# Four PSUM banks renamed at the start of a hybrid attention stage

## The chip, the cores and the metric

The kernel runs on one core of one Trainium2 chip. The metric is device microseconds (us) of one execution. One execution was profiled; its time and its span (first to last instruction) are given beside the runs that were timed without a profile.

The core's engines run side by side, each through its own list of instructions in order: PE (matrix products; PEld is its weight load), DVE, ACT and POOL (element-wise work), and SP, which issues the DMA transfers. They wait for each other through semaphores. PE writes its products into PSUM, eight banks of 128 partitions x 512 f32 values; DVE and ACT read them out.

## The reference, cut to what matters

Two transformer layers (latent attention, then differential attention, each with a convolutional feed-forward part) are followed by one hybrid layer, and the change is in that one:

```python
def hybrid_layer(x, g_mix, w_in, w_proj_a, w_proj_b, w_out, g_ffn, ...):
    h = rms_norm_2(x, g_mix)
    qa, ka, va, qb, kb, vb, qi, ki, wi, ga, gb = jnp.split(h @ w_in, SPLIT_POINTS, axis=-1)
    qa, ka, qb, kb, qi, ki = rope(...)             # each by heads of 64
    o_a = moba_attend(qa, ka, va)                  # 8 heads; causal at 256 tokens
    o_b = dsa_attend(qb, kb, vb, qi, ki, wi)       # 8 "sparse" heads: top 64 keys by an index score
    mixed = sigmoid(ga) * (o_a @ w_proj_a) + sigmoid(gb) * (o_b @ w_proj_b)
    x = x + mixed @ w_out
    x = x + hier_moe(rms_norm_2(x, g_ffn), ...)    # 32 experts, 2 for each token
    return x
```

There are 256 tokens, the width is 1024, and `w_in` gives 512 columns to each of qa, ka, va, qb, kb, vb and 2 x 1024 to the gates ga and gb.

## The kernel before, in words

**Products.** f32 operands are split into a high and a low part, and a product is three matmuls (lines 649 to 651: high x high, high x low, low x high). ACT makes the high part of a weight piece (line 1281), POOL the low part (line 611); a piece is 128 x 2048 values, and PE waits for the low part (`low_ready`). A buffer of four pieces goes round: ACT may write piece p when PE has used piece p-4 (`pieces_used`), SP may load it when POOL has finished piece p-4.

**Banks.** The whole program is written out by hand, engine by engine. `plan()` (line 109) lists the PSUM results ("groups") in the order in which PE makes them and gives each a bank. A group's turn is the number of groups that had the bank before it. PE may write a group (`begin`, line 638) only when the group before it in the same bank was released: `bank_moved` counts releases, and the engine that reads a group last raises it. `bank_full` tells the readers that a group is done. So the bank numbers decide whom PE waits for; the order of the instructions does not depend on them.

**The hybrid stage on PE.** First come the projections, each by tokens (`columns`: two groups of 128 tokens x 512 columns, 48 matmuls). A rotation (`rope`, line 1781) is DVE work on the two groups of qa, ka, qb or kb: it reads and rewrites the bank (lines 1793 and 1795) and writes the rotated tokens to SBUF (line 1800), which releases the bank. PE then transposes them (line 659, groups `qa_t`, `ka_t`, `qb_t`, `kb_t`), and ACT copies each transposed group to SBUF (line 1318), which releases it. Just ahead of the stretch of the change stand `qb`, `kb`, the transposes of `qb` and the masks' group `caus`.

Then an attention loop of 8 steps begins (line 1070), with two heads in a step and other work beside it (`hyb_beside`):

- PE makes the scores of step s (line 1081, banks 0 and 1). DVE adds the mask and takes the row maxima (lines 2091, 2095), ACT the exponentials (line 1585), DVE the normalisation (line 2113).
- Beside step 0, PE makes `vb` (the sparse heads' values, 48 matmuls of 512 columns) and then transposes the rotated `kb` (`kb_t`). ACT copies `kb_t` in its own step 0 and `vb` in its step 1, after that step's exponentials; these copies release the groups.
- Beside step 1, PE makes the gates g0 and g1, beside steps 2 to 7 one gate each (48 matmuls of 256 columns, lines 649 to 651). DVE scales each gate (line 2101), ACT takes its tanh one step later (line 1596), which releases it.
- From step 2 on, PE transposes the probabilities of two steps earlier (line 1108, banks 2 and 3), ACT copies them (line 1318), and from step 3 on PE makes the heads' outputs (line 1097, bank 4).

ACT's own order in step s is: the high parts of the next weight pieces, the exponentials, the copies of `kb_t` (step 0) or `vb` (step 1), the tanh, the copies of the transposed probabilities.

After the loop come the projections (`pa`, `pb`), the output product (`hyb_o`), the router, and 16 pairs of experts. Their weights, 12 MB a pair, stream through 8 buffers of 2 MB. SP issues the first load when the last head's output is done, the next two when POOL has made the low parts of certain pieces of `w_out`, and the rest when PE has used those pieces (`vacated`, line 556).

Of the kernel before, what the change touches and what calls it, by code (L numbers as in the profile page):

```python
# [108 lines left out]
def plan():  # L109


    G, A, BANK, TURN = {}, {}, [], []
    turn = [0]

    def one(b=None):
        if b is None:
            b = turn[0] % 8
            turn[0] += 1
        TURN.append(BANK.count(b))
        BANK.append(b)  # L120
        return len(BANK) - 1

    def groups(name, n, banks=None):
        G[name] = len(BANK)
        for x in range(n):
            one(banks and banks[x])

    def attention(name, beside=lambda s: None, banks=None, paired=False):
        heads, maps = STAGES[name]
        sc, tr, ou = A[name] = {}, {}, {}  # L130
        for s in range(heads + 3):
            if s < heads:
                for j in range(maps):
                    sc[s, j] = one(banks and banks[0][(maps * s + j) % len(banks[0])])
            beside(s)
            if 2 <= s < heads + 2:
                tr[s - 2] = one(banks and banks[1])
            if s >= 3:
                ou[s - 3] = ou[s - 4] if paired and s % 2 == 0 else one(banks and banks[2])

    def pairs(name, beside):
        steps, two = STAGES[name]
        sc, tr, ou = A[name] = {}, {}, {}
        for s in range(steps + 3):
            if s < steps:
                for j in range(two):
                    sc[s, j] = one(j)
            beside(s)
            if s >= 3:
                ou[s - 3] = one(4)  # L150
            if 2 <= s < steps + 2:
                for j in range(two):
                    tr[s - 2, j] = one(2 + j)

    for name, n in [("x0", 4), ("mla_down", 4), ("mla_t", 2), ("mla_t2", 2)]:
        groups(name, n)
    groups("mla_q0", 2, [4, 5])
    groups("mla_q1", 2, [6, 7])
    groups("mla_kv0", 4, [0, 1, 2, 3])
    groups("mla_qrt0", 1, [4])  # L160

    def mla_beside(s):
        if s in (0, 1):
            groups(f"mla_q{s + 2}", 2, [5 - s, 6 - s])
            groups(f"mla_qrt{s + 1}", 1, [7 - s])
        elif s == 2:
            groups("mla_kv1", 4, [7, 4, 5, 6])
        elif s == 3:
            groups("mla_qrt3", 1, [7])
        elif s == 4:  # L170
            groups("par", 3, [4, 5, 6])
        elif s == 6:
            groups("mla_o", 4, [4, 5, 6, 7])

    attention("mla_att", mla_beside, ([0, 1], 2, 3))
    for name, n in [("x1", 4)]:
        groups(name, n)
    groups("x2", 4, [0, 1, 2, 3])
    groups("diff_q", 5, [4, 5, 6, 7, 2])

    def diff_beside(s):
        if s in (6, 8, 10):
            groups(f"diff_t{s // 2 - 3}", 1, [2])
        if s in (0, 4):
            groups(f"diff_v{s // 4}", 2, [4, 5])
        elif s in (1, 3, 5):
            groups(f"diff_q{s}", 1, [6])
        elif s == 7:
            groups("diff_o", 4, [4, 5, 6, 7])

    attention("diff_att", diff_beside, ([0, 1, 7], 2, 3), paired=True)
    groups("diff_t3", 1, [2])
    for name, n in [("x3", 4), ("x4", 4), ("qi", 4), ("row", 1), ("qa", 2), ("qi_t", 2),
                    ("ki_t", 1), ("ka", 2), ("qa_t", 2), ("index", 8), ("va", 2), ("ka_t", 2), ("qb", 2), ("kb", 2),
                    ("qb_t", 2)]:
        groups(name, n)

    groups("caus", 1, [3])

    def hyb_beside(s):  # L200
        if s == 0:
            groups("vb", 2, [5, 6])
            groups("kb_t", 2, [7, 4])
        for n in GATES.get(s, []):
            groups(f"g{n}", 1, [5 + n % 3])
        if s in (8, 10):
            groups(f"pa{s // 2 - 4}", 2, [7, 5] if s == 8 else [6, 7])

    pairs("hyb_att", hyb_beside)
    groups("pb", 4, [0, 1, 5, 6])  # L210
    for name, n in [("hyb_o", 4), ("x5", 2), ("router", 1), ("x5b", 2), ("router1", 1), ("pos", 1)]:
        groups(name, n)
    W, w = {}, 0
    for name, n in [
        ("dq", 3), ("dkv", 2), ("up", 6), ("mla_wo", 4), ("ffn0", 3 * FM),
        ("qkv", 12), ("diff_wo", 4), ("ffn1", 3 * FM),
        ("qi", 3), ("qa", 2), ("ka", 2), ("va", 2), ("qb", 2), ("kb", 2), ("vb", 2),
        ("gates", 8), ("pa", 2), ("pb", 2), ("wout", 4), ("end", 0),
    ]:
        W[name] = w  # L220
        w += n
    return G, A, BANK, TURN, W
# [2086 lines left out]
```

## Time and profile before

| | |
|---|---|
| median of 3 runs | 1361.46 us (1360.91 to 1362.51) |
| the profiled execution | 1361.37 us, span 1359.6 us |
| PE busy | 1285.8 us, 95% of the span |
| POOL, ACT, DVE busy | 568.2, 549.0, 510.5 us |
| DMA, whole span | mean 251 GB/s |

The profiled execution lies 0.09 us below the median, and 1.8 us of its time lie outside the span. A row of a timeline gives the start (us from the span's start), the length, the engine, the source line, the operation, what it writes <- what it reads, and how many like instructions were merged; in brackets is how long the engine stood idle before it and what released it. The length of a matmul includes its way through the array: matmuls overlap, and the distance between two starts is what one costs.

### The profile page before, as it was taken

How to read it: one execution, taken by the hardware profiler on the slowest of the kernel's cores; microseconds unless marked ns; L12 is line 12 of the kernel's file. 1: busy time of each engine (PE TensorE's matmuls, PEld its weight loads, DVE VectorE, ACT ScalarE, POOL GpSimd, SP SyncE). 2: the span in 40 equal slices, each digit the busy share in tenths (PEclk: the TensorE clock that was granted, in tenths of full speed). 3: DMA queues.
4: the chain of work that ended last, by engine and by line, in shares of the span. 5: the costliest groups of instructions: out<-in, count | busy, mean ns of one | idle time of the engine just before them, and what ended most of it. 6: DMA issues, size and time to landing. Idle time of an engine off the chain costs nothing.

```text
span 1359.6 us, 20047 instructions
## 1 busy us (share of the span) xinstructions
PE 1285.8 (95%) x7971; PEld 958.3 (70%) x7971; DVE 510.5 (38%) x1307; ACT 549.0 (40%) x853; POOL 568.2 (42%) x132
## 2 busy tenths in 40 slices
PE   6999999999998899999999899999999999999996
PEld 5867899998986799999877788854445444454442
DVE  2334544445265454444657264431112111121113
ACT  4544655556477465555544465221111111111112
POOL 5532788885954188888568555400000000000000
PEclk9999999999999999999999899999999999999998
DMA  7622566654633176665446443599999999999994
GB/s 268 216 81 89 154 199 200 190 187 154 217 124 94 62 213 190 186 185 172 154 147 201 135 145 128 208 422 426 429 429 428 428 428 430 429 430 429 429 427 176
DMA packets 154821, 341.22 MB, mean 251 GB/s; under 512 B 8473, under 2 KB 119418, under 8 KB 142202
## 3 DMA queue, kind: packets, MB, share of 16 engines
q1 hardware_dynamic: 154746, 340.18, 67.2%
q8 instruction: 53, 0.87, 0.3%
q14 instruction: 22, 0.18, 0.0%
HBM read 339.10 MB, written 1.05 MB: 250 GB/s over the span
## 4 chain that ended last, share of the span: by engine, by line
PE 72%; DMA 15%; DVE 5%; ACT 4%; POOL 2%; issue 2%; SPq 0%; ACTq 0%; DVEq 0%
PE bank L649 16%; PE bank L651 15%; PE bank L650 15%; DMA ring<-in_w 10%; PE bank L1211 10%; PE bank L1237 5%; DMA xspare<-in_w 4%; PE bank L1163 2%; PE bank L748 2%; POOL parts L611 2%; PE bank L659 1%; ACT parts L1281 1%; PE bank L1193 1%; PE bank L1097 1%; PE bank L782 1%
## 5 line engine op out<-in xcount | busy, mean ns | idle before, releaser
L611 POOL TENSOR_TENSOR parts<-raw,parts 128x2048 fp32r<-128x2048 f32 (+4 forms) x128 | 568.0, 4465 | 305.5 <-ACT parts L1281 305.5
L649 PE MATMUL bank<-xh,parts 128*128 128x256 f32 x1032 | 289.0, 280 | 12.1 <-ACT room L1318 5.9
L650 PE MATMUL bank<-xl,parts 128*128 128x256 f32 x1032 | 286.7, 278 | 0.0
L651 PE MATMUL bank<-xh,parts 128*128 128x256 f32 x1032 | 286.6, 278 | 0.0
L1281 ACT ACTIVATE parts<-raw 128x2048 fp32r<-128x2048 f32 (+4 forms) x128 | 235.9, 1853 | 33.1 <-PE bank L649 18.0
L1211 PE MATMUL bank<-ring,room 128*64 128x512 f32 x768 | 226.2, 594 | 8.6 <-DMA ring<-in_w 5.8
L649 PEld LDWEIGHTS bank<-xh,parts 128*128 128x128 f32 x1032 | 194.5, 189 | 18.9 <-issue 10.6
L650 PEld LDWEIGHTS bank<-xl,parts 128*128 128x128 f32 x1032 | 195.3, 189 | 0.8
L651 PEld LDWEIGHTS bank<-xh,parts 128*128 128x128 f32 x1032 | 194.6, 189 | 0.0
L1211 PEld LDWEIGHTS bank<-ring,room 128*64 128x64 f32 x768 | 73.3, 137 | 112.5 <-issue 112.5
L649 PE MATMUL bank<-parts,xh 128*128 128x512 f32 (+5 forms) x304 | 114.6, 377 | 9.6 <-POOL parts L611 2.8
L1237 PE MATMUL bank<-ring,room 128*64 128x512 f32 x384 | 113.3, 595 | 0.7 <-ACT room L1642 0.7
L650 PE MATMUL bank<-parts,xh 128*128 128x512 f32 (+5 forms) x304 | 112.0, 368 | 0.0
L651 PE MATMUL bank<-parts,xl 128*128 128x512 f32 (+5 forms) x304 | 112.0, 368 | 0.0
L1642 ACT ACTIVATE room<-bank 128x512 f32<-128x512 f32 x16 | 9.6, 597 | 193.6 <-PE bank L1222 193.6
L651 PE MATMUL bank<-parts,hl 128*128 128x512 f32 x192 | 75.6, 394 | 0.0
L649 PE MATMUL bank<-parts,hh 128*128 128x512 f32 x192 | 74.6, 389 | 0.8 <-POOL parts L611 0.8
L650 PE MATMUL bank<-parts,hh 128*128 128x512 f32 x192 | 75.3, 392 | 0.0
L1458 ACT ACTIVATE room<-bank,room 128x256 f32<-128x256 f32 x64 | 32.7, 561 | 102.2 <-PE bank L651 101.1
L649 PEld LDWEIGHTS bank<-parts,xh 128*128 128x128 f32 x304 | 57.9, 190 | 22.4 <-issue 4.9
L1318 ACT ACTIVATE room<-bank 128x512 f32<-128x512 f32 (+1 forms) x75 | 41.1, 581 | 77.3 <-PE bank L659 35.2
L1237 PEld LDWEIGHTS bank<-ring,room 128*64 128x64 f32 x384 | 34.5, 137 | 50.2 <-issue 48.0
(255 smaller groups left out, 1804.4 us busy)
## 6 DMA issues: line engine op xcount, KB each, us to landing
ring<-in_w SPq DMA_DIRECT2D x71, 2048.0 KB, 23.1
raw<-in_ffn_w_up SPq DMA_DIRECT2D x88, 512.0 KB, 4.9
room<-in_w SPq DMA_DIRECT2D x12, 2048.0 KB, 20.1
raw<-in_ffn_w_down SPq DMA_DIRECT2D x44, 512.0 KB, 3.9
xspare<-in_w SPq DMA_DIRECT2D x11, 2048.0 KB, 26.8
raw<-in_w_in SPq DMA_DIRECT2D x40, 512.0 KB, 4.2
raw<-in_diff_w_qkv SPq DMA_DIRECT2D x24, 512.0 KB, 4.5
raw<-in_mla_w_o SPq DMA_DIRECT2D x8, 512.0 KB, 4.6
```

The lines of the kernel that those rows point to most:

```text
L611: pool.tensor_tensor(low[:, p % PARTS, 0:n], raw[:, p % RING, 0:n], high[:, p % PARTS, 0:n], ALU.subtract).then_inc(low_ready, 1)
L649: first = pe.matmul(out_, a[0], b[0], start=start, stop=False)
L650: pe.matmul(out_, a[0], b[1], start=False, stop=False)
L651: return first, pe.matmul(out_, a[1], b[0], start=False, stop=stop)
L659: ins = pe.transpose(b[0:cols, at:at + rows], src, ident[0:rows, 0:rows])
L748: ins = pe.matmul(b[:, t * S:t * S + S], qs[n][:, t * P:t * P + P], ks[n], start=n == 0, stop=n == len(qs) - 1)
L1163: ins = pe.matmul(bank[2 + k // 4][:, P * (k % 4):P * (k % 4) + P], xn[:, t, P * k:P * k + P], Sel[:, t].rearrange("p e c -> p (e c)"), st ...
L1211: ins = pe.matmul(bank[x][CAP * e:CAP * e + CAP, :], XgT[:, k, CAP * e:CAP * e + CAP], rows_of(j, x, e, k, EF), start=k == 0, stop=k == KT ...
L1237: ins = pe.matmul(bank[1 + hf][CAP * e:CAP * e + CAP, :], hidT[:, k, CAP * e:CAP * e + CAP], rows_of(j, 2, e, k, D)[:, 512 * hf:512 * hf + ...
L1281: act.activation(high[:, p % PARTS, 0:n], raw[:, p % RING, 0:n], ACT.Copy).then_inc(high_ready, 1)
L1318: act.activation(dst, src, func, scale=scale).then_inc(bank_moved[BANK[g]], 1)
L1458: act.activation(fbuf[b][a], bank[b][:, a * S:a * S + S], ACT.Identity, bias=par(3, a), scale=par(1, a)).then_inc(centre, 1)
```

## The change

Three of the four groups that PE makes beside step 0 get another bank; nothing else is edited.

```diff
     def hyb_beside(s):
         if s == 0:
-            groups("vb", 2, [5, 6])
-            groups("kb_t", 2, [7, 4])
+            groups("vb", 2, [2, 4])
+            groups("kb_t", 2, [7, 5])
         for n in GATES.get(s, []):
             groups(f"g{n}", 1, [5 + n % 3])
```

No instruction is added, removed or moved on any engine. What changes is who had each bank before. `qb` lies in banks 2 and 3, `kb` in 4 and 5, `qb_t` in 6 and 7, `caus` in 3, and the gates g0, g1 and g2 in 5, 6 and 7, in both kernels.

| group | bank before: the group there ahead of it | bank now: the group there ahead of it |
|---|---|---|
| `vb`, tokens 0 to 127 | 5: `kb`, tokens 128 to 255 | 2: `qb`, tokens 0 to 127 |
| `vb`, tokens 128 to 255 | 6: `qb_t`, first | 4: `kb`, tokens 0 to 127 |
| `kb_t`, first | 7: `qb_t`, second | the same |
| `kb_t`, second | 4: `kb`, tokens 0 to 127 | 5: `kb`, tokens 128 to 255 |
| gate g0 | 5: `vb`, tokens 0 to 127 | 5: `kb_t`, second |
| gate g1 | 6: `vb`, tokens 128 to 255 | 6: `qb_t`, first |
| first transposed probabilities | 2: `qb`, tokens 0 to 127 | 2: `vb`, tokens 0 to 127 |
| first heads' output | 4: `kb_t`, second | 4: `vb`, tokens 128 to 255 |

PE at the start of `vb`, behind the scores of step 0 (line 1081); the semaphores that an instruction waits for stand in brackets:

```order
 L1081 MATMUL bank1<-room 128x256 [waits bank_moved1]
-L649 MATMUL bank5<-parts,xh 128x512 [waits bank_moved5,low_ready]
-L649 MATMUL bank6<-parts,xh 128x512 [waits bank_moved6]
+L649 MATMUL bank2<-parts,xh 128x512 [waits bank_moved2,low_ready]
+L649 MATMUL bank4<-parts,xh 128x512 [waits bank_moved4]
```

The first matmul of `vb` now waits for a release of bank 2 in place of bank 5, and the first one of its second group for bank 4 in place of bank 6.

PE at the end of `vb`: the transposes of `kb` (line 659) and then the scores of step 1; the gate g0 in bank 5, which follows them, has the same row in both kernels:

```order
 L659 MATMUL bank7<-cs,room 128x128 [waits bank_moved7,bank_moved4]
-L659 MATMUL bank4<-cs,room 128x128 [waits bank_moved4,bank_moved5]
-L659 MATMUL bank4<-cs,room 128x128 x3
+L659 MATMUL bank5<-cs,room 128x128 [waits bank_moved5]
+L659 MATMUL bank5<-cs,room 128x128 x3
 L1081 MATMUL bank0<-room 128x256 [waits bank_moved0]
```

The second transposed group goes from bank 4 to bank 5, so g0 stands behind its copy now, not behind the copy of `vb`.

ACT in its steps 0 and 1: the copies of `kb_t` (128x4x128), two high parts (line 1281), the exponentials of step 1 (line 1585), the copies of `vb` (128x512):

```order
 L1318 ACTIVATE room<-bank7 128x4x128 [waits bank_full7]
-L1318 ACTIVATE room<-bank4 128x4x128 [waits bank_full4]
+L1318 ACTIVATE room<-bank5 128x4x128 [waits bank_full5]
 L1281 ACTIVATE parts<-raw 128x2048 [waits pieces_used,piece_here2]
 L1281 ACTIVATE parts<-raw 128x2048 [waits pieces_used,piece_here3]
 L1585 ACTIVATE xn,att<-room,att 128x256 [waits neg_max]
-L1318 ACTIVATE room<-bank5,st 128x512 [waits bank_full5]
-L1318 ACTIVATE room<-bank6,st 128x512 [waits bank_full6]
+L1318 ACTIVATE room<-bank2,st 128x512 [waits bank_full2]
+L1318 ACTIVATE room<-bank4,st 128x512 [waits bank_full4]
```

The copy that releases bank 5 for g0 is now the second of the list, ahead of the high parts and the exponentials, where it was the first copy of `vb` behind them.

## Rows read from the trace of the kernel before

**Rows 1.** The profile's page: the span in 40 slices (tenths busy, clock, DMA).

```profile
PE   6999999999998899999999899999999999999996
PEclk9999999999999999999999899999999999999998
DMA  7622566654633176665446443599999999999994
```

**Rows 2.** Waits, 740 to 900 us: who waited for whom, total us, times, longest.

```profile
PE bank L649 <- ACT room L1318: 5.9, 1, 5.9
PE bank L649 <- DVE room L1800: 2.7, 1, 2.7
```

**Rows 3.** Timeline of PE, 739 to 746 us.

```profile
739.94 1.03 PE L659 MATMUL bank<-cs,room 128*128 128x128 f32 x8
741.77 1.14 PE L1081 MATMUL bank<-room 64*128 64x256 f32 x8
745.59 0.47 PE L649 MATMUL bank<-parts,xh 128*128 128x512 f32 x1 [2.68 <-DVE room L1800]
```

**Rows 4.** Timeline of DVE: the ends of the rotations of `qb` and `kb`.

```profile
730.86 0.69 DVE L1800 TENSOR_TENSOR room<-bank,room 128x512 f32<-128x512 f32 x1
...
742.45 0.69 DVE L1800 TENSOR_TENSOR room<-bank,room 128x512 f32<-128x512 f32 x1
...
744.75 0.69 DVE L1800 TENSOR_TENSOR room<-bank,room 128x512 f32<-128x512 f32 x1
```

**Rows 5.** Timeline of PE, 756 to 786 us.

```profile
756.67 1.03 PE L659 MATMUL bank<-cs,room 128*128 128x128 f32 x8
757.63 1.14 PE L1081 MATMUL bank<-room 64*128 64x256 f32 x8
764.66 0.55 PE L649 MATMUL bank<-xh,parts 128*128 128x256 f32 x1 [5.88 <-ACT room L1318]
...
777.77 1.14 PE L1081 MATMUL bank<-room 64*128 64x256 f32 x8
778.84 0.39 PE L649 MATMUL bank<-xh,parts 128*128 128x256 f32 x1
...
784.42 1.04 PE L1108 MATMUL bank<-cs,xn 128*128 128x128 f32 x8
```

**Rows 6.** Timeline of ACT, 757 to 765 us.

```profile
757.30 1.08 ACT L1318 ACTIVATE room<-bank 128x512 f32<-128x512 f32 x2 [6.77 <-PE bank L659]
758.27 3.71 ACT L1281 ACTIVATE parts<-raw 128x2048 fp32r<-128x2048 f32 x2
...
763.84 1.25 ACT L1318 ACTIVATE room<-bank,st 128x512 f32<-128x512 f32 x2
```

**Rows 7.** Windows: stretch, its us, busy us of PE, PEld, DVE, ACT, POOL; PEclk, DMA, GB/s.

```profile
743.00:746.00 3.00, 0.41 (x2) 0.39 (x3) 2.93 (x7) 2.98 (x3) 2.46 (x1) 1.00 0.19 66
746.00:752.00 6.00, 6.00 (x28) 4.92 (x27) 2.43 (x5) 2.64 (x9) 6.00 (x2) 1.00 0.47 151
...
757.00:759.00 2.00, 1.77 (x15) 1.17 (x13) 0.20 (x1) 1.70 (x3) 0.00 (x0) 1.00 0.02 6
...
764.60:768.20 3.60, 3.54 (x16) 3.58 (x17) 0.00 (x0) 0.48 (x1) 3.60 (x2) 0.50 0.66 203
```

**Rows 8.** Timeline of PE inside g0 and at the end of g1.

```profile
765.01 0.41 PE L650 MATMUL bank<-xl,parts 128*128 128x256 f32 x1
768.21 0.33 PE L650 MATMUL bank<-xl,parts 128*128 128x256 f32 x1
768.49 0.28 PE L649 MATMUL bank<-xh,parts 128*128 128x256 f32 x1
...
777.56 0.28 PE L651 MATMUL bank<-xh,parts 128*128 128x256 f32 x1
```

**Rows 9.** Timeline of POOL (low parts of weight pieces).

```profile
720.83 18.45 POOL L611 TENSOR_TENSOR parts<-raw,parts 128x2048 fp32r<-128x2048 f32 x4 [2.48 <-ACT parts L1281]
743.54 9.18 POOL L611 TENSOR_TENSOR parts<-raw,parts 128x2048 fp32r<-128x2048 f32 x2 [4.26 <-ACT parts L1281]
760.26 9.05 POOL L611 TENSOR_TENSOR parts<-raw,parts 128x2048 fp32r<-128x2048 f32 x2 [7.55 <-ACT parts L1281]
```

**Rows 10.** Timeline of SP: the first loads of the experts' weights.

```profile
846.62 0.33 SPq L578 DMA_DIRECT2D room<-in_w  x1
855.05 26.14 SPq L578 DMA_DIRECT2D ring<-in_w  x6
```

**Rows 11.** Windows, the experts' stage (columns as in rows 7).

```profile
875.00:1330.00 455.00, 442.40 (x2421) 218.68 (x2420) 91.80 (x221) 66.67 (x96) 0.00 (x0) 1.00 1.01 427
```

## The prediction

> **What bounds the kernel now.** I read the page's slices first. PE is busy at nine tenths or more nearly everywhere up to the last third, and the DMA from slice 26 on [rows 1]. In slice 23, about 748 to 782 us, PE drops to eight tenths, and it is the only slice inside the run whose granted clock is below nine tenths. That is where the attention loop of the hybrid layer begins.
>
> Next the waits. From 740 to 900 us, two of PE's waits are long and stand alone: 5.9 us for an ACT copy (line 1318) and 2.7 us for a DVE rotation (line 1800) [rows 2]. The timelines put them in place. PE starts the scores of step 0 at 741.77 and the first matmul of `vb` at 745.59, after 2.68 us of idleness [rows 3]. It starts the scores of step 1 at 757.63 and the first matmul of g0 at 764.66, after 5.88 us [rows 5]. Both are waits for bank 5. The second rotation of `kb` ends at 744.75 + 0.69 = 745.44, and `vb` starts 0.15 us later [rows 3, 4]. The two copies of `vb` begin at 763.84 and take 1.25 us; the first ends near 764.46, and g0 starts 0.2 us later [rows 5, 6].
>
> From 875 us on the DMA is full (share 1.01, 427 GB/s) to 1330 us [rows 11]: the experts' stage runs as fast as their weights arrive. What decides whether time won at 745 and 764 us reaches the end is therefore when that stream starts. Its first load is at 846.62, the next at 855.05 [rows 10], and the code starts each on something that PE, or POOL behind PE and ACT, finishes. No clock time starts it, and no transfer that runs on by itself.
>
> **The change, wait by wait.** No instruction is added or moved, so the sum consists of waits and of the clock.
>
> *`vb`.* It now needs bank 2, which `qb`'s first rotation released. Even the second of `qb`'s rotations ends at 730.86 + 0.69 = 731.55 [rows 4], eleven microseconds before PE comes. The other condition is the low part of its first piece: the four pieces that POOL made from 720.83 to 739.28 are those of `kb` and `vb` [rows 9], so both are there. Scores are followed by the next matmul 1.07 us after their start where nothing is waited for (777.77 to 778.84) [rows 5], so `vb` starts at 741.77 + 1.07 = 742.84 and gains 745.59 - 742.84 = **2.75 us**. Its second group needs bank 4, released at 742.45 + 0.69 = 743.14 [rows 4]. PE gets there after 12 of the 48 matmuls, and the whole of `vb` took 756.67 - 745.59 = 11.08 us [rows 3, 5], so that is 2.8 us later, at 745.6: no wait. The second group of `kb_t` needs the second rotation (745.44) and is written near 754.4: no wait, and it cost none before.
>
> *g0.* It now waits for the second copy of `kb_t`, not for the first of `vb`. Those two copies ran from 757.30 to 758.38, behind the transposes that start at 756.67 [rows 5, 6], and they move with them. PE, held by nothing, would start g0 at 757.63 + 1.07 = 758.70; the copy's release needs about 0.15 us (as the rotation's did), which gives 758.53. So the margin is 0.2 us, and a miss of it costs tenths. Gain 764.66 - 758.70 = **5.96 us**. The low parts of g0 and g1 are ready at 743.54 + 9.18 = 752.72 [rows 9]. g1 needs bank 6, which has been free since `qb_t` was copied.
>
> *The clock.* After the 5.88 us of idleness the granted clock stands at 0.50, that is 1.2 GHz, from 764.6 to 768.2; in the stretches before, and after the 2.68 us, it is 1.00 [rows 7]. Sixteen matmuls start between 765.01 and 768.21, one each 0.21 us, against 0.118 from 768.49 to 777.56 [rows 8]. With g0 starting straight behind the scores nothing lowers the clock. Two bounds for what that gives: g0 and g1 took 777.77 - 764.66 = 13.11 us; the next gate, g2, took 784.42 - 778.84 = 5.58 [rows 5], so two would take 11.16, a gain of 1.95. By the later rate inside g0 and g1, 96 x 0.118 + 0.2 for the first gives 11.5, a gain of 1.6. I take **1.8 us**, between them.
>
> The Trainium skill ("TensorE: Matmul & The Clock Gate", section "Part 1: The HAM clock gate") says that idleness gates the clock to half, and that how many slow matmuls follow changes from run to run; it names 6, 11 and 14 for one kernel. By its lowest figure this term would be an estimated 6 x 0.094 = 0.6 us and the sum 1.2 us smaller. The trace agrees on the halving; it holds one execution, so it cannot show the spread.
>
> *What the two new neighbours cost.* The first transposed probabilities (bank 2) and the first heads' output (bank 4) now stand behind ACT's copies of `vb`. Those ended at 763.84 + 1.25 = 765.09 [rows 6] and move up by at least the 2.75 us, to 762.3. The probabilities' transposes began at 784.42 [rows 5]; 10.5 us earlier is 773.9. The cover is 11.6 us, so this costs nothing.
>
> *What is late next.* g2 needs a low part that POOL makes first in its pair from 760.26 on, that is by 764.8 [rows 9], and by 762.1 when ACT's part before it comes 2.75 us earlier. PE reaches g2 at 778.84 - 10.5 = 768.3, so 6 us are in hand, where there were 14. If that cover were gone, PE would wait as long as POOL is late.
>
> *Sum.* 2.75 + 5.96 + 1.8 = 10.5 us. From then on every step of the loop is PE's own work with its waits inside it, ACT, DVE and POOL follow PE, and the experts' stream starts 10.5 us earlier. The profiled execution's 1361.37 us (0.09 below the median) becomes **1350.9 us**, 0.8% less.
>
> **The rivals.**
>
> 1. *The clock term is not there.* The clock falls somewhere else in these steps, or the drop cost little in the executions that were timed. For it: the drop's size is known from one execution. Against it: no idleness is left that is as long as the 2.68 us that lowered nothing. The time would be 1361.37 - 8.7 = 1352.7.
> 2. *Only the first wait goes.* g0 waits for something that ends almost with the copy of `vb`. For it: POOL's piece ends at 764.8 and the copies of `vb` at 765.1. Against it: both end after g0 had started (764.66), and POOL's piece is g2's, not g0's. The time: 1361.37 - 2.75 = 1358.6.
> 3. *Nothing arrives at the end.* The experts' stage takes 455 us and more at a full DMA [rows 11]. If that stream did not start earlier, or ran into a later limit of its own, the time would stay at 1361.4. Against it is that all its starts hang on PE, ACT and POOL (first row of rows 10: the last head's output).
> 4. *Slower, by the new neighbours.* PE waits at the first transposed probabilities until ACT has copied `vb`. It decides from the point where that copy comes 11.6 us late, and to end slower it must eat the 10.5 us too: 22.1 us late, and more than 2.7 beyond that to be measured. At 3 us beyond it the time is 1364.4. ACT has only two high parts (3.71 us [rows 6]) and one step's exponentials in front of that copy, so I see nothing that could do it.
>
> **How the numbers follow.** The full sum has a chance of 0.80, rival 1 0.10, rival 2 0.05, rival 3 0.03, rival 4 0.02. The first three are faster by over 0.2% (2.7 us, about what a measurement of this kernel can tell from no change; rival 2 by a hair), rival 3 is no change. So faster 0.95, same 0.03, slower 0.02. The range runs from the full sum with the larger clock term (1361.46 - 10.66 = 1350.8) less 1.1 us, the reach of the three runs around their median, to rival 1 (1352.7) plus the same: 1349.7 to 1353.8. That leaves out rivals 2 to 4, one in ten.
>
> **What the profile after would show.** `vb`'s first matmul straight behind the scores of step 0, and no row of idleness for a rotation there. g0's first matmul about 1.1 us behind the scores of step 1, near 756 us, with a granted clock of 1.00 through g0 and g1 and a length of 11.2 to 11.5 us for both. The scores of step 2 near 767.3 us. The first load of the experts' weights near 836.1 and the next near 844.5. The DMA's full stretch is as long as before. The forecast would be wrong if g0 showed a new releaser (POOL's line 611 or ACT's 1281), if the transposed probabilities of the first heads waited for line 1318, or if the experts' loads kept their times while PE came earlier.

## The result, and the profile after

| | before | after |
|---|---|---|
| median (range, runs) | 1361.18 us (1360.69 to 1362.51, 4) | 1351.72 us (1349.97 to 1354.34, 4) |
| profiled execution, span | 1361.37, 1359.6 | 1351.99, 1350.2 |
| ratio of the runs, 95% interval | | 0.9902 (0.9874 to 0.993) |

The median of the changed kernel's runs lies in the forecast range, 0.8 us above the forecast. The ratio makes more of the change: 0.9902 x 1361.46 = 1348.1 us, 1.6 us below the range. The four runs on each side, taken alone, lie 9.5 us apart (0.993, the end of the interval); why the ratio makes almost 4 us more of them, these runs do not show.

The page's slices of the changed kernel, against [rows 1]:

```profile
PE   6998999999998899999999999999999999999996
PEclk9999999999999999999999999999999999999998
DMA  8623466664643166665355544599999999999994
```

The dip in slice 23 is gone from PE's row and from the clock's.

PE's timeline in the changed kernel, 742 to 776 us, against [rows 3, 5]:

```profile
742.76 1.14 PE L1081 MATMUL bank<-room 64*128 64x256 f32 x8
743.83 0.51 PE L649 MATMUL bank<-parts,xh 128*128 128x512 f32 x1
...
754.95 1.03 PE L659 MATMUL bank<-cs,room 128*128 128x128 f32 x8
755.91 1.14 PE L1081 MATMUL bank<-room 64*128 64x256 f32 x8
756.99 0.39 PE L649 MATMUL bank<-xh,parts 128*128 128x256 f32 x1
...
768.08 1.14 PE L1081 MATMUL bank<-room 64*128 64x256 f32 x8
...
774.91 1.03 PE L1108 MATMUL bank<-cs,xn 128*128 128x128 f32 x8
```

Both brackets are gone. `vb` starts 1.07 us behind the scores of step 0, g0 1.08 us behind those of step 1, and g0 with g1 takes 768.08 - 756.99 = 11.09 us where it took 13.11. I measure this stretch from here on as **the section**: from the scores of step 0 to the transposes of the first probabilities. It was 784.42 - 741.77 = 42.65 us and is 774.91 - 742.76 = 32.15. That is 10.50 us less; the sum had 10.51. The whole section begins 0.99 us later in this execution, for reasons in earlier stages (see the last section), so only 9.5 us of it show in the position of what follows.

ACT's timeline in the changed kernel, against [rows 6]:

```profile
755.58 1.08 ACT L1318 ACTIVATE room<-bank 128x512 f32<-128x512 f32 x2 [4.05 <-PE bank L659]
756.55 3.73 ACT L1281 ACTIVATE parts<-raw 128x2048 fp32r<-128x2048 f32 x2
...
762.13 1.25 ACT L1318 ACTIVATE room<-bank,st 128x512 f32<-128x512 f32 x2
```

The copies of `kb_t` end at 756.66, and g0 starts at 756.99. The copies of `vb` end at 763.38, 11.5 us ahead of the transposes that now stand behind them.

Windows of the changed kernel over `vb`, over g0 with g1, and over 455 us of the experts' stage (columns as in [rows 7, 11]), and then SP's first expert loads, against [rows 10]:

```profile
743.80:755.00 11.20, 11.20 (x51) 9.12 (x50) 5.55 (x10) 5.82 (x11) 9.24 (x2) 1.00 0.38 118
757.00:768.00 11.00, 11.00 (x98) 10.95 (x96) 4.25 (x13) 8.19 (x13) 9.45 (x3) 1.00 0.41 133
865.50:1320.50 455.00, 442.37 (x2419) 218.69 (x2418) 91.83 (x221) 66.68 (x96) 0.00 (x0) 1.00 1.01 427
```

```profile
837.10 0.33 SPq L578 DMA_DIRECT2D room<-in_w  x1
845.53 26.14 SPq L578 DMA_DIRECT2D ring<-in_w  x6
```

The granted clock is 1.00, that is 2.4 GHz, in all three stretches, and the experts' stream starts 9.52 us earlier and runs at the same 427 GB/s. What was won at 745 and 764 us arrives at the end.

### The profile page after: what moved, and what is told of

Read it like the earlier page. It is cut to its first block, busy times and chain, and to the rows that moved or that the text cites. A ratio compares the mean times of both kernels' runs of the same rounds, so it can differ in the third digit from the quotient of the medians.

```text
span 1350.2 us, 20047 instructions
## 1 busy us (share of the span) xinstructions
PE 1284.8 (95%) x7971; PEld 957.8 (71%) x7971; DVE 510.6 (38%) x1307; ACT 548.9 (41%) x853; POOL 568.3 (42%) x132
## 4 chain that ended last, share of the span: by engine, by line
PE 73%; DMA 15%; DVE 4%; ACT 4%; POOL 2%; issue 2%; SPq 0%; ACTq 0%; DVEq 0%
PE bank L649 16%; PE bank L651 15%; PE bank L650 15%; DMA ring<-in_w 11%; PE bank L1211 10%; PE bank L1237 5%; DMA xspare<-in_w 4%; PE bank L1163 3%; PE bank L748 2%; POOL parts L611 2%; PE bank L659 1%; PE bank L1193 1%; ACT parts L1281 1%; PE bank L1081 1%; PE bank L1097 1%
## 5 line engine op out<-in xcount | busy, mean ns | idle before, releaser
L649 PEld LDWEIGHTS bank<-xh,parts 128*128 128x128 f32 x1032 | 194.8, 189 | 12.7 <-POOL parts L611 4.6
```

The costliest lines, as they stand in the source:

```text
L649: first = pe.matmul(out_, a[0], b[0], start=start, stop=False)
```

## The experiments

Each run's ratio is against runs of the kernel before on the same chip. These runs varied far more than the first four: 1359.96 to 1373.56 us in 29 (median 1363.38) beside e1 to e4, 1359.93 to 1373.76 in 20 (median 1362.09) beside e5 to e8. A ratio is therefore uncertain by 3 to 5 us, and the verdicts on the terms rest on the section.

**e1: the changed kernel again.** No edit.

> The changed kernel once more, in more rounds. My theory (two waits of 2.75 and 5.96 us and a clock term of about 1.8 us, 10.5 us in all, the rest of the program untouched): 1350.9 us, ratio 0.9923, with runs up to 2 us to either side because short half-clock stretches elsewhere (after waits of 1.6 to 3.1 us that both kernels have) come in some executions and not in others. Rival: the ratio of 0.990 that the first runs gave is true, and there is a fourth term of 2 to 3 us somewhere; then 1348 us, and a stage other than the start of the attention loop is shorter in the trace. In the trace, from the scores of step 0 to the transposes of the first probabilities: 32.15 us again (42.65 in the kernel before).

Measured: median 1351.07 us (1350.19 to 1359.46, 6 runs), ratio 0.9901 (0.9862 to 0.994). The section is 774.46 - 742.31 = 32.15 us again. The forecast's ratio of 0.9923 lies in both intervals, and so does 0.990. The trace shows no fourth place behind the section that became shorter. Ahead of it there is one, in this profile as in the first one of the changed kernel: from the end of a wait at 452 us to the idle-filling matmuls behind it (line 678) PE takes 5.6 us, where the kernel before took 7.2. The code up to there is the same in both kernels, and of the two profiles e11 and e12 below, which are of one kernel, the first takes 7.2 us and the second 5.6. So this place changes from execution to execution, and its 1.6 us are not shown to come from the banks.

**e2: the first wait alone.**

```diff
-            groups("vb", 2, [5, 6])
+            groups("vb", 2, [6, 5])
```

> The kernel before with the two groups of vb in banks 6 and 5 in place of 5 and 6, so that vb starts without waiting for the second rotation of kb, while g0 still waits for a copy of vb, now the second one. My theory: the first wait goes (2.75 us), everything behind it comes earlier by that, and g0 starts behind the second copy, 0.6 us later than behind the first; the idleness before g0 grows to about 6.5 us and the half clock stays. Sum 1361.3 - 2.75 + 0.6 = 1359.1 us, ratio 0.998 to 0.999. Rival (the waits hide each other, so that one alone gives nothing): no change, 1361.3, with the idleness before g0 longer by the full 2.75 us or more.

Measured: median 1363.06, ratio 0.999 (0.9968 to 1.0013). PE's timeline:

```profile
741.01 1.14 PE L1081 MATMUL bank<-room 64*128 64x256 f32 x8
...
761.78 0.55 PE L649 MATMUL bank<-xh,parts 128*128 128x256 f32 x1 [6.46 <-ACT room L1318]
...
782.12 1.04 PE L1108 MATMUL bank<-cs,xn 128*128 128x128 f32 x8
```

The idleness before g0 grows by 0.58 us and not by 2.75, as worked out. The section is 41.11, 1.5 us less than in the kernel before and 1.1 less than in e8 below; 2.15 was expected. The waits did give it: from the scores of step 0 to g0 PE took 22.89 us in the kernel before and takes 20.77 here, 2.12 less. Behind g0's start the half clock took more, 13.50 us for g0 with g1 where it was 13.11. The ratio's interval holds the expected gain and no change as well.

**e3, e11, e12: the second wait alone**, three executions with a profile.

```diff
-            groups("vb", 2, [5, 6])
+            groups("vb", 2, [5, 2])
...
-            groups(f"g{n}", 1, [5 + n % 3])
+            groups(f"g{n}", 1, [7 - n % 3])
...
-            groups(f"pa{s // 2 - 4}", 2, [7, 5] if s == 8 else [6, 7])
+            groups(f"pa{s // 2 - 4}", 2, [5, 7] if s == 8 else [6, 5])
...
-    groups("pb", 4, [0, 1, 5, 6])
+    groups("pb", 4, [0, 1, 7, 6])
```

> The kernel before with vb in banks 5 and 2 and the gates counted down from bank 7 (7, 6, 5) in place of up from 5, with pa and pb mirrored to match: vb still waits for the second rotation of kb, g0 waits for the first copy of kb_t and no longer for vb. My theory: the first wait stays at 2.7 us, the 5.88 us before g0 go, and with them the half-clock stretch: 1361.3 - 5.96 - 1.8 = 1353.5 us, ratio 0.994, granted clock 1.00 through g0 and g1. Rival without a clock term: 1355.3, ratio 0.9956.

> The kernel of e3 once more, one execution with a profile. Theory: vb's half clock comes in part of the executions here as in the kernel before. Rival (it belongs to this kernel's banks): in every execution of this kernel.

> As e11, one more execution. Theory: in part of the executions. Rival: in every execution of this kernel.

Measured: e3 has a median of 1356.84 (12 runs), ratio 0.9936 (0.9913 to 0.9959). The single times of e11 and e12 are 1354.65 and 1357.34. Section: 37.62, 34.85 and 34.86 us. Expected were 42.65 - 5.96 - 1.8 = 34.9. (The ratio does not decide about the clock term: its interval holds the theory's 0.994 and the rival's 0.9956.) Why e3 stands out is seen in PE's timeline and in the windows behind the first wait, which this kernel keeps:

```profile
744.98 0.77 PE L649 MATMUL bank<-parts,xh 128*128 128x512 f32 x1 [2.68 <-DVE room L1800]
...
758.82 1.04 PE L659 MATMUL bank<-cs,room 128*128 128x128 f32 x8
```

```profile
745.00:750.00 5.00, 5.00 (x12) 3.94 (x13) 2.81 (x5) 3.03 (x9) 5.00 (x2) 0.50 0.26 70
```

and the same of e11:

```profile
746.64 0.47 PE L649 MATMUL bank<-parts,xh 128*128 128x512 f32 x1 [2.68 <-DVE room L1800]
...
757.71 1.04 PE L659 MATMUL bank<-cs,room 128*128 128x128 f32 x8
```

```profile
746.60:752.00 5.40, 5.36 (x24) 4.44 (x25) 2.87 (x5) 3.09 (x9) 5.40 (x2) 1.00 0.30 80
```

In e3 the granted clock is at 0.50, 1.2 GHz, behind 2.68 us of idleness, and `vb` takes 758.82 - 744.98 = 13.84 us. In e11, with the same instructions in the same banks, it is at 1.00, and `vb` takes 11.07. So the first wait has a clock term as well: up to 2.8 us, in part of the executions.

**e4: the second wait kept, filled with work.** Kernel before, and between the scores of step 1 and g0:

```diff
+                if s == 1:
+                    keep_clock(22, begin(A_["hyb_att"][1][0, 0]))
                 for n in GATES.get(s, []):
```

> The kernel before, with 22 matmuls of 512 columns whose result nobody reads put into bank 2 between the scores of step 1 and g0: about 5.1 us of PE work inside the wait of 5.88 us. Both waits for bank 5 stay, only the idleness goes. My theory: the clock stays at 1.00, g0 and g1 take 11.2 to 11.5 us in place of 13.1, g0 starts where it did: 1361.3 - 1.8 = 1359.5 us, ratio 0.9987. Rival (the slow matmuls behind the wait come from something else, as the load of the weights or SBUF traffic): g0 and g1 keep their 13.1 us, 1361.3 us, ratio 1.000.

Measured: median 1366.16, ratio 1.0009 (0.9986 to 1.0032), which is too wide to show 1.8 us. (The median itself lies 2.8 us above that of the kernel before; the profile, one of the shorter executions, does not show why.) The trace does show the term:

```profile
765.73 0.35 PE L649 MATMUL bank<-xh,parts 128*128 128x256 f32 x1 [0.67 <-ACT room L1320]
...
777.20 1.14 PE L1083 MATMUL bank<-room 64*128 64x256 f32 x8
```

g0 starts 7.04 us behind the start of step 1's scores, as before (7.03), and g0 with g1 takes 777.20 - 765.73 = 11.47 us where it took 13.11. Windows from g0's start:

```profile
765.70:769.00 3.30, 3.27 (x28) 3.30 (x29) 0.00 (x0) 0.46 (x1) 3.30 (x2) 1.00 0.57 166
769.00:777.00 8.00, 8.00 (x71) 8.00 (x69) 0.00 (x0) 1.92 (x1) 4.67 (x2) 1.00 0.61 196
```

The wait is the same, PE was idle only in its last 0.67 us, and the clock stayed: the half clock comes from the idleness. The section, 41.00 us, is 1.2 to 1.7 below that of e8 and of the first profile of the kernel before. That is less than the whole term, since the matmuls of g0 and g1 start 0.118 us apart here, as in [rows 8], and 0.113 apart in the changed kernel, at the same granted clock.

**e5: e3 with the first wait filled.**

```diff
                 if s == 0:
+                    keep_clock(11, begin(G["vb"] + 1))
                     by_token(G["vb"], W["vb"], X, [4, 4], [512])
```

> The kernel of e3 (second wait gone, first wait kept) with 11 matmuls of 512 columns that nobody reads put into the first wait, about 2.5 us of PE work inside its 2.68 us, into the bank where vb's second group follows. The profile of e3 showed half clock behind the first wait (vb 13.84 us long in place of 11.08), that of the kernel before and of e4 did not. Theory now: the 2.68 us of idleness also lower the clock in part of the executions, at 2.8 us each time; so this kernel never shows half clock at 744 to 753 us, vb takes 11.1 us, and its mean lies below that of e3 by up to 2.8 us (ratio near 0.992 to 0.993 where e3 had 0.9936). Rival: the clock falls there whatever PE does; then vb takes 13.8 us in the profile, or the mean is that of e3.

Measured: median 1355.44, ratio 0.9948 (0.9928 to 0.9968); section 34.88, no half clock at 744 to 753 us. The trace is as expected, but an empty wait also comes through without the drop. The time does not tell the two kernels apart (0.9936 for e3, intervals overlapping). Inconclusive.

**e6: the changed kernel with two waits of other stages filled.**

```diff
                 up(b, 0)
+                if l == 0:
+                    keep_clock(8, bank[1])
                 up(b + 1, 1)
...
             outputs_transposed(3)
+            keep_clock(6, begin(G["x3"]))
             moved(pe, G["diff_t3"])
```

> The changed kernel with matmuls that nobody reads in two waits of other stages: 8 behind the first product of the first feed-forward part (a wait of 1.92 us for POOL at 150.9 us) and 6 ahead of the last part of the differential layer's output product (a wait of 1.56 us at 452 us). Theory: half-clock stretches that come behind these waits in some executions and not in others make part of the spread; filled, they are gone from the trace at 150 to 156 and 450 to 456 us, the mean is 1 to 2 us below that of the changed kernel (ratio 0.989 to 0.990), and the spread smaller. Rival: the spread comes from elsewhere, or the dummies are in the way of what PE waits for; then the mean stays at the changed kernel's 1351 to 1353 us or rises by some tenths.

Measured: median 1351.00 (1349.14 to 1356.45, 6 runs), ratio 0.9921 (0.9893 to 0.9949). Windows of the changed kernel, and of e6 under them:

```profile
150.00:156.00 6.00, 5.09 (x30) 5.09 (x31) 4.75 (x12) 3.69 (x6) 6.00 (x3) 0.72 0.62 176
450.00:456.00 6.00, 4.14 (x19) 3.32 (x20) 1.65 (x4) 2.79 (x5) 4.58 (x1) 1.00 0.00 0
```

```profile
150.00:156.00 6.00, 5.88 (x51) 5.67 (x50) 4.52 (x11) 3.98 (x6) 6.00 (x3) 1.00 0.62 171
450.00:456.00 6.00, 5.82 (x26) 4.46 (x25) 2.13 (x3) 2.10 (x6) 4.42 (x1) 1.00 0.03 7
```

At 150 us the drop is absent here; but e7, which leaves that wait empty, has a granted clock of 1.00 there too, so one profile does not show that the filling did it. e6 has the shortest span of all (1348.6 us) but the same median as the changed kernel, and its six runs spread as widely. So nothing here shows that these two drops make much of the spread.

**e7: the new neighbour's cover.** The changed kernel, ACT's copies of `vb` later:

```diff
-                if s == 1:
+                if s == 2:
                     for t in range(NT):
                         copy(G["vb"] + t, vb[:, t, :], ...)
```

with the lines moved from ahead of the tanh to behind it.

> The changed kernel, with ACT's two copies of vb moved from its step 1 to the end of step 2, behind the tanh of g0 and g1 and ahead of the copies of the first transposed probabilities: 12 us later. It tells how much cover there is for the new neighbour (the first transposed probabilities in bank 2). My theory: ACT ends the tanh at 774.8 us and the first copy 0.65 us later, PE is at these transposes at 774.9: a wait of 0.5 to 0.8 us, everything else the same, so the change's time plus 0.5 to 1 us. If the cover was smaller than the 11.6 us that I worked out, the wait is 1 us and more.

Measured: median 1352.86, ratio 0.9928 (0.99 to 0.9956). PE at the first probabilities:

```profile
773.99 1.06 PE L1108 MATMUL bank<-cs,xn 128*128 128x128 f32 x8 [0.45 <-ACT room L1318]
```

A wait of 0.45 us (0.5 to 0.8 expected), and a section of 32.76 us, 0.61 longer. The cover was about as long as worked out.

**e8, e9, e10: the kernel before, three more profiles.** No edit.

> The kernel before, unchanged, one more execution with a profile, to see behind which waits the granted clock falls. Theory: always behind the 5.88 us before g0; behind the 2.68 us before vb in part of the executions (then vb takes 13.8 us in place of 11.1, and the time is 2.8 us longer). Rival: the 2.68 us never lower the clock in this kernel, and e3's stretch has another cause.

> The kernel before, unchanged, one execution with a profile. It counts how often the 2.68 us before vb are followed by half clock (so far, among the kernels with that wait empty: not in the kernel before, not in e4, not in e8, yes in e3). Theory: in part of the executions, so somewhere among these four looks once or twice; vb then takes 13.8 us in place of 11.1. Rival: only the kernel of e3 does it, by its other banks. If the execution is one of the long ones (1366 us and more), the trace shows where such time goes: theory, more half-clock stretches; rival, the experts' stage.

> As e9: the kernel before, one more execution with a profile. Theory: half clock behind the 5.88 us always, behind the 2.68 us in part of the executions. Rival: never behind the 2.68 us in this kernel.

Measured: 1362.20, 1366.06 and 1368.77 us; sections 785.13 - 742.89 = 42.24, 788.79 - 744.31 = 44.48 and 791.69 - 747.31 = 44.38. In all three both waits are there (2.68 or 2.69 and 5.88 us), and half clock follows the second. Behind the first it stays at 1.00 in e8. In e9 and e10 it falls, a little later than in e3. PE's timeline and the windows of e9:

```profile
744.31 1.14 PE L1081 MATMUL bank<-room 64*128 64x256 f32 x8
748.14 0.47 PE L649 MATMUL bank<-parts,xh 128*128 128x512 f32 x1 [2.68 <-DVE room L1800]
...
760.81 1.03 PE L659 MATMUL bank<-cs,room 128*128 128x128 f32 x8
...
788.79 1.04 PE L1108 MATMUL bank<-cs,xn 128*128 128x128 f32 x8
```

```profile
748.10:750.00 1.90, 1.86 (x7) 1.58 (x8) 1.90 (x4) 1.00 (x1) 1.90 (x1) 0.83 0.00 0
750.00:753.00 3.00, 3.00 (x8) 2.29 (x8) 0.97 (x2) 2.00 (x8) 3.00 (x2) 0.54 0.37 85
753.00:756.00 3.00, 3.00 (x14) 2.44 (x13) 0.00 (x0) 0.08 (x1) 2.21 (x1) 1.00 0.76 265
```

The same of e10:

```profile
747.31 1.14 PE L1081 MATMUL bank<-room 64*128 64x256 f32 x8
751.13 0.47 PE L649 MATMUL bank<-parts,xh 128*128 128x512 f32 x1 [2.68 <-DVE room L1800]
...
763.79 1.04 PE L659 MATMUL bank<-cs,room 128*128 128x128 f32 x8
...
791.69 1.03 PE L1108 MATMUL bank<-cs,xn 128*128 128x128 f32 x8
```

```profile
753.00:756.00 3.00, 3.00 (x9) 2.36 (x8) 0.96 (x2) 2.00 (x8) 3.00 (x2) 0.57 0.36 79
```

`vb` took 12.67 us in e9 and 12.66 in e10, 1.6 more than at full clock. With e3, e4, e11 and e12 that makes eight profiled executions with the first wait empty: three of them (e3, e9, e10) with half clock behind it. The rival that it belongs to e3's banks falls, since the kernel before does it too.

e9 and e10 are long for reasons outside the section as well. e9 has half clock at 150 us (1.6 us; see the last section). The section of e10 begins at 747.31, 5.5 us later than in the first profile. PE shows no more waits in the feed-forward part ahead of it, and the granted clock reads 1.00, but its matmuls stand further apart. Two starts that are twelve matmuls apart, in e10 first, then in the first profile of the kernel before:

```profile
489.98 0.28 PE L649 MATMUL bank<-xh,parts 128*128 128x256 f32 x1
...
491.39 0.28 PE L649 MATMUL bank<-xh,parts 128*128 128x256 f32 x1
```

```profile
490.05 0.28 PE L651 MATMUL bank<-xh,parts 128*128 128x256 f32 x1
...
491.41 0.28 PE L651 MATMUL bank<-xh,parts 128*128 128x256 f32 x1
```

Twelve of them take 1.41 us in e10, 0.118 each, and 1.36 in the other, 0.113 each. From one group of idle-filling matmuls (line 678) to the next, 458.62 to 657.66 in e10 and 457.32 to 652.15 in the first profile, that is 199.04 against 194.83 us.

e12 shows the same slower pace in the first feed-forward part, far ahead of the section. 110 us of it in e12, then in e11, the same kernel:

```profile
190.00:300.00 110.00, 110.00 (x787) 103.41 (x787) 50.41 (x122) 61.69 (x75) 88.90 (x21) 1.00 0.60 182
190.00:300.00 110.00, 110.00 (x801) 103.17 (x800) 51.52 (x124) 62.54 (x77) 92.00 (x21) 1.00 0.62 190
```

At the same granted clock e12 gets through 787 matmuls there and e11 through 801, and e12's execution is the longer one by 2.7 us, with the same section.

## Why the prediction fell short

By its own steps:

- **The two waits** were right. From the scores of step 0 to `vb` PE took 745.59 - 741.77 = 3.82 us and takes 1.07, from those of step 1 to g0 it took 7.03 and takes 1.08: 2.75 and 5.95 less (2.75 and 5.96 forecast). e3's kernel at full clock leaves 34.85 us of the section and the change 32.15, which gives 2.70 for the first. The second and its clock together are worth 42.24 to 42.65 less 34.86, so 7.4 to 7.8 (5.96 + 1.8 = 7.76 forecast).
- **The clock behind the second wait** was right in kind (e4) and about right in size. g0 with g1 took 13.11, 12.52, 13.16 and 13.07 us in the four profiles of the kernel before and takes 11.09 in the changed kernel: 1.4 to 2.1 us, 1.9 on average, 1.8 taken. That the first two profiles differ by 10.50 us where the sum had 10.51 is partly luck: this term was 2.02 there, and from the scores of step 2 to the first probabilities PE took 6.65 us before and 6.83 after.
- **The step that failed is the clock behind the first wait.** I wrote that in the stretches before, "and after the 2.68 us, it is 1.00 [rows 7]", priced it at nothing, and argued in rival 1 with "the 2.68 us that lowered nothing". That was one execution's luck. In three of eight profiles half clock follows this wait, for 1.6 us (e9, e10) or 2.8 us (e3), and in the six profiles in which the wait is gone or filled (the change, e1, e2, e5, e6, e7) `vb` always takes 11.1 us. That the wait is the cause is therefore likely but not shown: three drops that had nothing to do with it would all fall among those eight of the fourteen profiles one time in six or seven. Over the four profiles of the kernel before, the section averages 43.4 us. The changed code's is 32.15 to 32.16 in all three of its profiles (the change, e1, e6). So by these profiles the change is worth 10.1 to 12.3 us, 11.3 on average: the sum was right for an execution like the one I had read, and about 0.8 us too small as a mean of four.
- **The range's width** failed with it. I took "1.1 us, the reach of the three runs around their median"; the kernel before ranges over 14 us in the 29 runs beside e1. With 11.3 in place of 10.5 the time is 1361.46 - 11.3 = 1350.2, inside the range. The rest, 2 us down to the ratio's 1348.1, is no further than the intervals reach (up to 0.993, 1351.9 us, for the first ratio and 0.994, 1353.3 us, in e1). Its cause stays open. No profile shows another gain by the change; how long executions fall on either kernel may make the difference, which was not shown.
- **Cover and neighbours** were right: no new releaser on g0, the margin of 0.2 us held, and the 11.6 us of cover were 11.5 (ACT's rows of the changed kernel; e7 agrees).
- **Nothing lost at the end** (rival 3) was right: the experts' stream moved with PE and kept its rate. (One reading was off, without effect: the DMA stands at nine tenths from slice 27 on, not 26 [rows 1].)

The Trainium skill ("TensorE: Matmul & The Clock Gate", section "Part 1: The HAM clock gate") says, of a kernel's start, that the number of slow matmuls changes from run to run. I used that only to lower the sum. Behind the first wait the traces show a change from run to run as well, and there it raises the sum: `vb` took 11.1, 12.7 and 13.8 us.

Left open: why matmuls of 256 columns start 0.118 us apart in one stretch and 0.113 in another at the same granted clock. Over a whole feed-forward part it makes about 4 us (e10, e12). It is not bound to one choice of banks, since e12 has it and e11, the same kernel, does not.

## What to carry to other kernels

A bank's turn order is a dependency like any other: a group that is read late (here ACT's copy behind a step's exponentials) should hand its bank to a group that is written late, and renaming banks cost no instruction here. Price a PE wait as its idleness plus what the clock takes behind it, and take the second part from several profiles, since the same wait, on the same instructions, lowered the clock in one execution and not in the next. To see a term of 1 to 3 us in a kernel whose runs spread over 10, measure a section between two instructions, not the whole time.

## What the runs showed that I had not expected

Short waits are followed by half clock in some executions and not in others. Behind 2.68 us of idleness it came in three of eight profiles. Behind 1.92 us at 150.8 us it came in e8 and e9 and not in the first profile of the kernel before or in e10 (granted clock over 150 to 156 us: 0.72, 0.72, 1.00 and 1.00). Behind 1.56 us at 450 us it came in all four profiles of the kernel before, the first of which reads

```profile
450.00:456.00 6.00, 5.87 (x19) 4.67 (x20) 1.27 (x3) 1.38 (x4) 3.34 (x1) 0.72 0.22 61
```

and in neither of the changed kernel's (1.00 in the first and in e1). The banks do not explain that: e11 has the drop (0.72) and e3 and e12, the same kernel, do not (1.00). Each of these two drops is worth 1.6 us. Between the first two profiles they go opposite ways and cancel; the 0.99 us by which the changed kernel's section begins later are smaller differences between 422 and 480 us. Behind a wait of 1.52 us at the start of the experts' stage it came in e2, e3, e4 and e7, where it cost 1.5 to 2.9 us, and in none of the other ten.

In e9 the matmuls behind the wait ran at full spacing first (starts at 748.44, 748.67, 748.91 and 749.14 us from the second on), and the windows put the drop about a microsecond into the busy stretch (0.83 over 748.1 to 750, then 0.54). So a half-clock stretch need not begin where the idleness ends, and what lies ahead of it is to be looked at too.
